# Hybrid decoder layer: the attention's row maxima moved behind the other VectorE work of a step

## The diff under test

The two calls of `fox_max` move from just behind `lo(t)` to behind all work of the mLSTM, S5 and forget-gate rows in VectorE's step t. What still comes behind them are the last output copies, the merging, the slabs of the modulation and the residuals. Nothing is added, dropped or resized, and the other engines' programs are unchanged.

```diff
@@ -1527,10 +1527,6 @@
                     lo(t)
                 if t == 3:
                     lo(4)
-                p = t - FOX_AT - 3
-                if 0 <= p < 12:
-                    fox_max(2 * p)
-                    fox_max(2 * p + 1)
                 if t == 1:
                     coefficients()
                     dve.wait_ge(s_const, 6)
@@ -1622,6 +1618,10 @@
                                                op1=ALU.subtract).then_inc(s_ylo, 1)
                 if t in (32, 34, 36):
                     nft_row((t - 32) // 2)
+                p = t - FOX_AT - 3
+                if 0 <= p < 12:
+                    fox_max(2 * p)
+                    fox_max(2 * p + 1)
                 if t == NA + 2:
                     fox_out_copy(2)
                     fox_out(3)
```

## The program it belongs to

```python
h = rmsnorm(x, norm1_g) * (1 + sc1) + sh1
z = h @ w_in + b_in                       # one combined input projection
# three mixers on slices of z: S5, mLSTM (4 heads of 96), forgetting attention (6 heads of 64)
# forgetting attention, per head and block of 128 query rows:
s = q @ k.T + (F[t] - F[s])               # F: running sum of log forget gates
s = where(t >= s_pos, s, -inf)
p = softmax(s)                            # row maximum, exp, row sum
o = p @ v
merged = sigmoid(gates) * (three mixers, each projected up)
x = x + g1 * (merged @ w_out)
x = x + g2 * swiglu(rmsnorm(x, norm2_g) * (1 + sc2) + sh2)
out = rmsnorm(x, final_g)
```

## Baseline

| what | value |
|---|---|
| time, median of 3 | 851.86 us |
| profiled execution, its own time | 851.86 us |
| span in the profile | 850.0 us |
| TensorE matmuls (PE) busy | 828.2 us (97%) |
| VectorE (DVE) busy | 456.5 us (54%) |
| ScalarE (ACT) busy | 317.3 us (37%) |
| GpSimd (POOL) busy | 47.3 us (6%) |
| TensorE's granted clock, mean | 0.995 of full speed |
| share of TensorE in the chain that ended last | 92% |

### One profiled run, no edit

One profiled execution on the slowest core, in us unless ns is written; L12 is line 12 of the kernel. 1 busy time (PEld: TensorE's weight loads), 2 busy tenths in 40 slices (PEclk: granted clock), 3 DMA queues, 4 the chain that ended last, 5 costly groups with the idle time before them and its releaser, 6 DMA issues.

```text
span 850.0 us, 10510 instructions
## 1 busy us (share of the span) xinstructions
PE 828.2 (97%) x3912; PEld 670.9 (79%) x3912; DVE 456.5 (54%) x741; ACT 317.3 (37%) x476; POOL 47.3 (6%) x74
## 2 busy tenths in 40 slices
PE   5999999999999999999999999999999999999996
PEld 3578888877878778878888888888888888888885
DVE  6789977246679864336875773333333333222222
ACT  4536445333222554442346463333332222222231
POOL 5300000000000000000003110000000000000010
PEclk9899999999999999999999999999999999999999
DMA  8834223358785121125234143333333333333322
GB/s 344 271 68 124 75 75 78 86 165 266 260 297 174 50 75 51 52 74 173 75 100 124 51 123 98 92 91 92 97 99 99 99 99 93 93 90 107 95 68 99
DMA packets 149372, 100.67 MB, mean 118 GB/s; under 512 B 11072, under 2 KB 142552, under 8 KB 148312
## 3 DMA queue, kind: packets, MB, share of 16 engines
q1 hardware_dynamic: 149128, 100.14, 39.1%
q10 hardware_dynamic: 208, 0.05, 0.0%
HBM read 97.03 MB, written 2.10 MB: 117 GB/s over the span
## 4 chain that ended last, share of the span: by engine, by line
PE 92%; DVE 3%; DMA 3%; SPq 1%; issue 1%; ACT 0%; DVEq 0%; ACTq 0%
PE bank L1792 26%; PE bank L1794 26%; PE bank L1793 26%; DMA modB<-in_mod_w 3%; PE bank L2035 1%; PE bank L1939 1%; PE bank L1959 1%; PE bank L1970 1%; PE bank L2060 1%; PE bank L2014 1%; PE bank L2026 1%; DVE sacc L1669 1%; PE bank L2011 0%; PE bank L1911 0%; DVE mt L1471 0%
## 5 line engine op out<-in xcount | busy, mean ns | idle before, releaser
L1792 PE MATMUL bank<-h_lo,whi 128*128 128x512 f32 x688 | 275.0, 400 | 0.3 <-ACT uj L727 0.2
L1794 PE MATMUL bank<-h_hi,wlo 128*128 128x512 f32 x688 | 268.8, 391 | 0.0
L1793 PE MATMUL bank<-h_hi,whi 128*128 128x512 f32 x688 | 268.6, 390 | 0.0
L1792 PEld LDWEIGHTS bank<-h_lo,whi 128*128 128x128 f32 x688 | 129.7, 189 | 32.0 <-issue 6.2
L1794 PEld LDWEIGHTS bank<-h_hi,wlo 128*128 128x128 f32 x688 | 129.6, 188 | 27.9
L1793 PEld LDWEIGHTS bank<-h_hi,whi 128*128 128x128 f32 x688 | 129.8, 189 | 27.1 <-issue 1.2
L712 ACT ACTIVATE whi<-raw 128x1024 fp32r<-128x1024 f32 x60 | 63.4, 1058 | 164.2 <-PE bank L1794 118.3
L1222 DVE TENSOR_TENSOR wlo<-raw,whi 128x1024 fp32r<-128x1024 f32 x60 | 73.3, 1223 | 89.8 <-ACT whi L712 89.6
L1794 PE MATMUL bank<-a_hi,wlo 128*128 128x512 f32 x176 | 68.5, 389 | 0.0
L1792 PE MATMUL bank<-a_lo,whi 128*128 128x512 f32 x176 | 68.5, 389 | 0.0
L1793 PE MATMUL bank<-a_hi,whi 128*128 128x512 f32 x176 | 68.5, 389 | 0.0
(11 more groups left out here) (360 smaller groups left out, 1027.0 us busy)
## 6 DMA issues: line engine op xcount, KB each, us to landing
raw<-in_ffn_w SPq DMA_DIRECT2D x60, 512.0 KB, 3.7
raw<-in_w_in SPq DMA_DIRECT2D x44, 512.0 KB, 4.0
slab<-in_mod_w SPq DMA_DIRECT2D x32, 512.0 KB, 5.6
modA<-in_mod_w SPq DMA_DIRECT2D x4, 1024.0 KB, 11.4
modB<-in_mod_w SPq DMA_DIRECT2D x4, 1024.0 KB, 18.3
raw<-in_w_out SPq DMA_DIRECT2D x8, 512.0 KB, 3.6
raw<-in_ffn_w SPq DMA_DIRECT2D x8, 384.0 KB, 3.2
xtok<-in_x SPq DMA_DIRECT2D x4, 512.0 KB, 5.9
```

What stands on the lines that cost most here:

```text
L1792: mm(dst, w_h, m_l, start=first, stop=False)
L1793: mm(dst, w_h, m_h, start=False, stop=False)
L1794: return mm(dst, w_l, m_h, start=False, stop=last)
```

## On the chip

Change in run time: +0.66%.

The changed kernel took 856.85 us (median, 855.71 to 859.18) against 851.67 us (850.97 to 852.09) for the kernel before beside it: 5.2 us more, a ratio of 1.0066 with a 95% interval of 1.0048 to 1.0085. It is slower, and by more than the 3.5 us that were forecast. The two medians come from four executions each; the ratio gives 5.6 us, and 1.0066 times the kernel before is 857.3 us, just beyond the upper edge of the range (857.2). All 21 recorded executions of the changed kernel have a median of 857.47 us, and 13 of them lie beyond that edge. The profiled execution took 857.25 us, its span is 855.4 us, and its mean granted clock is 0.991 where it was 0.995.

The account below looks back on a forecast made before the run. The prediction took TensorE to bound the kernel, so its new idle time adds to the total: 851.9 + 1.0 (step 35) + 2.4 (step 36) + 0.2 (step 39), written as 855.4 us, range 853.8 to 857.2.

Parts of the forecast that it names:

- the 3.5 us that were forecast: Whole kernel: the forecast slowdown, from a starting time of 851.9 us to 855.4 us; slower was given 0.88.
- the range: Whole kernel: the forecast time was to lie between 853.8 and 857.2 us.
- TensorE bounds the kernel: Whole kernel: TensorE is busy 828.2 of 850.0 us, so the change costs the idle time put between its matmuls.
- the scores wait for the exponentials: Attention: each row maximum on VectorE releases a ScalarE exponential; TensorE's next pair of scores waits for both.
- Step 35: Maxima behind 4.7 us of head and variance work: second exponential near 285.4, scores began at 284.54; TensorE waits about 1.0 us.
- Step 36: Late square root, then norm and forget-gate rows ahead of the maxima: scores delayed about 3.35 us, 2.4 us of it new.
- The other steps have slack: Steps 34, 37, 38, 41, 42: no added delay; in the last four 0.7 to 3.5 us goes ahead, scores come later.
- step 39: VectorE has 1.3 us of work ahead of the maxima there; this may add 0.2 us.
- the sum: Whole kernel: 851.9 + 1.0 + 2.4 + 0.2 us, written as 855.4 us; no later TensorE idle time takes the delay back.

Follow-up runs that it names:

- run 16: Not a follow-up run: the words belong to "TensorE had run 16 matmuls of one column", where "run" is a verb and 16 counts matmuls.

## Review

### Why the prediction was right in direction and too small

- **The cause.** The kernel is 5.2 us slower (ratio 1.0066) because in two of VectorE's steps the attention's row maxima now wait behind long mLSTM work, so the exponentials and a copy queued between them on ScalarE are late, and TensorE stands idle. With the maxima of these two steps, 35 and 36, alone put back ahead, the kernel took 852.59 us against 852.46 us for the kernel before it: nothing of the loss was left. In the profiled execution about 3.2 us are the delay by waiting, and another 3.2 us are TensorE at a lower granted clock in two stretches behind it.
- **The forecast that TensorE bounds the kernel, so that its new idle time is added whole: held.** The idle time showed in the distance from one pair of scores to the next, and nothing later took it back. Later idle time did exist: an idle stretch of 0.84 us stood at 311.21 us before, but it moved along with the delay and was 0.84 us again, at 314.83 us.
- **The forecast that the scores wait for the exponentials: held in its effect.** The trace has one more link. TensorE does a transpose ahead of the scores, and the idle stretches end with the copy that this transpose needs, which stands between the two exponentials in ScalarE's program.
- **Step 35, where the maxima move behind the last mLSTM head and the variance, forecast at 1.0 us of waiting: held,** 0.94 us. With this step alone late the kernel took 853.66 us, and one idle stretch of 0.9 us stood in its trace.
- **Step 36, where they move behind the norm and the forget-gate rows, forecast at 2.4 us more: held in kind, a little large,** 2.10 us. The forecast had the square root on ScalarE 0.85 us late, through the exponentials of step 35; it was 0.64 us late. With step 36 alone late, and so the square root on time, the delay was 2.40 us and the kernel took 857.0 us; that 2.40 is not the forecast's 2.4 us, which was what a late square root would add to a wait of 1.0 us.
- **The other steps have slack, step 39 adds 0.2 us: held,** 0.16 us from one pair of scores to the next; the ten other pairs left late together gave 852.59 us against 852.46 us.
- **The step that failed: the sum.** It was 1.0 + 2.4 + 0.2 us and nothing else, as if each microsecond of idle TensorE cost one microsecond. (These terms and 851.9 us make 855.5 us, not the 855.4 us that were written.) What the sum left out is the granted clock, a term of 3.2 us. Behind the idle stretch of 1.89 us the 128x512 matmuls started 0.43 us apart instead of 0.23 us, with the clock low from about 294.2 to 297.7 us, and the window of 295 to 300 us shows a mean clock of 0.73; from 355 to 360 us it was 0.66. In both stretches the clock was at half of full speed, and they cost 1.58 and 1.61 us. The Trainium skill, page "TensorE: Matmul & The Clock Gate", section "What's actually happening", says that the gate passes either half or all of the pulses, 1.2 or 2.4 GHz; the traces agree, with 0.43 against 0.23 us between starts.
- **That the idle time brought the low clock is shown by filling it, for the first stretch.** With 4 and 8 extra matmuls in the two idle stretches the scores were exactly as late as in the changed kernel (16.71 against 16.70 us from pair 1 to pair 3), the clock was 1.00 in both places, and the kernel took 855.18 us, a ratio of 1.0037 to the kernel before it: 2.7 to 3.2 us more, the waiting alone, and near the 3.5 us that were forecast. The first low stretch stands in both traces with an idle stretch of about 2 us and in none of the four traces without it. The second does the same, but it comes 60 us later, and what links it to the idle time stays open.
- **The range failed for the same reason.** Its upper end was 857.2 us; 13 of the 21 recorded executions lie beyond it, and the ratio gives 857.3 us. Across its recorded executions the changed kernel took 855.3 us in the mean at a clock of 0.995 or above (4) and 858.1 us at 0.991 or below (13). The forecast of 855.4 us is about the time of the rarer case, in which the mean clock does not fall.

### What to carry to other kernels

When one engine's small job releases another engine's small job that releases the bound engine, its place in the step counts more than its length: in step 36, 1.1 us of mask and row maxima moved behind 4.25 us of other work made TensorE's next scores 2.4 us late when nothing else was moved. Look for steps where the work put ahead is longer than the time until the bound engine needs the result, and follow what those late results delay in the next step. A new idle stretch on TensorE is to be priced with the clock: here 3.2 us of waiting came with about as much again in the profiled execution. Matmuls that nobody reads, put into the idle time, gave that part back.

### What the runs showed of the hardware

- A low stretch costs about the same each time, 1.58 and 1.61 us in the changed kernel and 1.55 and 1.62 us with step 36 alone late, though it was not the same work that ran in it.
- The second low stretch, from about 356 to 359 us, came some 60 us after the idle time, with no idle row on TensorE between 338 and 355 us. It stood in both traces with the idle stretch of about 2 us (the whole change, and step 36 alone late) and in none of the four traces with that stretch filled or absent. What links it to the first is open; this was not tried.
- Just ahead of that stretch TensorE had run 16 matmuls of one column (1.84 us from 352.57) and then small ones. Two low stretches with no idle time near them also came behind 16 such matmuls: one from about 226.7 us with the gaps filled, one from about 253.6 us with step 35 alone late. In the kernel before the same 16 matmuls ran at 348.79 us and the clock stayed at 1.00, so they alone do not bring it down each time. Whether they take part in it was not tried.
- So the low stretches are not wholly the idle time's. Of the recorded executions, those with a mean clock below 0.995 were 4 of 21 for the kernel before, 1 of 10 with steps 35 and 36 early, 6 of 10 with step 35 alone late, 3 of 4 with step 36 alone late, 2 of 6 with the idle time filled, and 17 of 21 for the changed kernel. These counts say neither where the clock was low nor that it never was: the profiled execution with the gaps filled has a mean of 0.995 and one low stretch.
- Even at equal mean clock the executions differ by over 2 us: the kernel before took 850.81 to 853.25 us with a mean clock of 0.995 in both. Differences of a few microseconds are to be read inside the stage, from one pair of scores to the next, where traces of the same delay agree to 0.01 us (16.70 and 16.71 us).
